# Gathering an MoE pair's tokens by an indirect transfer, with some weight slots doubled and two weights loaded later

## The chip, the cores and the metric

The kernel runs on one core of a Trainium2 chip. The metric is the device time of one execution in microseconds, as the median of several runs.

## The reference, cut to what matters

One decoder layer on 256 tokens of width 1024, in float32: an input projection, two groups of attention heads with a relative-position bias, an output projection, a hierarchical mixture of experts (32 experts in 4 groups, two experts of the best group for each token), and a gate (PLE) at the end.

```
h = rms_norm(x, attn_norm);  qa, ka, va, qb, kb, vb = split(h @ w_in)
x = x + concat(norm(swa(qa, ka, va, bias)), norm(moba(qb, kb, vb, bias))) @ w_out
h = rms_norm(x, ffn_norm)
group = argmax(h @ w_rg + b_rg);  top 2 experts of 8 in the group, with weights w
x = x + sum over the two experts e:  w_e * ((silu(h @ w_g[e]) * (h @ w_u[e])) @ w_d[e])
x = x + sigmoid(rms_norm(x, ple_norm) @ w_ple_gate) * rms_norm(p @ w_ple_proj, ple_out_norm)
```

Each expert has 6.3 MB of weights (gate 1024x512, up 1024x512, down 512x1024); all 32 are read, 201 MB.

## The kernel before, in words

Five engines run one program each, ordered by semaphores written out by hand. Tokens lie in two tiles of 128 (j = 0, 1).

**Start.** SP's queue loads x, then w_in (eight blocks), then w_out (four blocks of 1 MB, line 259). ScalarE (ACT) squares x, puts the bias by distance into a small table in DRAM (line 794) and reads it back as a 2 MB table of diagonals, in rows of 1 KB (line 797). Then ACT's program goes on with the squares of the first q, k and v (line 804), scales half of w_out (line 862) and runs the exponentials of the softmax (line 825). VectorE (DVE) adds the bias to the scores and takes maxima (line 1082). GpSimd (POOL) takes powers, scales the other half of w_out (line 341) and scales the probabilities (line 361). PE runs the input projection (line 412), scores (line 455), transposes of the probabilities (line 468), products with v (line 479), the output projection (line 498), the router's logits (line 519), and between them the transposes of p (line 601) and the projection of p (line 586). The router's ranks come from products with `member` (lines 593, 594, 608, 610).

**Loop over 16 pairs of experts.** A pair's weights are 12 slots of 1 MB in `ring`: 0 to 3 gate, 4 to 7 up, 8 to 11 down (two halves by two experts). For each expert of a pair, 64 token slots are kept; the two fill the 128 columns of a tile. DVE builds a 0/1 matrix `sel` (token by slot, line 1174) and PE gathers the tokens with it as a matrix product, 16 matmuls of 128x128 into two PSUM banks (line 623), which ACT copies to `xTe` (line 912). PE then runs gate and up (line 640) in four groups, ACT and DVE make silu(gate) * up, PE transposes that (line 665) and the weighted `sel` (line 671), runs down (line 654), and `mix` (line 679) spreads the result over the tokens, which DVE adds to x (line 1271). PE's order in `pair_step(previous)` weaves the four gate and up groups of this pair with the mixes of the previous pair and the gather of the next.

SP issues the load of a slot for the next pair when PE has read it (`slots_read`), slot by slot, in order:

```
for s in range(RING):
    sp.wait_ge(slots_read, RING * previous + (s + 1))
    sp.dma_start(ring[:, s, :], expert_slot(pair, s)).then_inc(slot_in[s], 16)
```

The loads of pair 0 are issued after the bias table has landed (slots 0 to 5) and after the input projection (6 to 11), since `w_in` lies in the second half of `ring`.

**End.** `w_ple_gate` (4 MB) lies in `pg_space`, which the attention used; SP loads it once the attention's last product with v is done (line 273), and GpSimd scales it in eight pieces (line 384). After the last pair PE transposes x (line 737) and multiplies by `w_ple_gate` (line 745); it waits for all eight scaled pieces first. ACT, DVE and SP finish and store.

## Time and profile before

| | us |
|---|---|
| median of 3 runs | 659.81 (659.43 to 661.83) |
| the profiled execution | 659.17 |
| its span | 656.7 |
| busy in the span: PE / DVE / ACT / POOL | 629.8 / 151.5 / 131.2 / 42.5 |
| bytes moved | 223.06 MB, mean 340 GB/s |
| share of PE in the chain that ended last | 88% |

The profile is one execution recorded by the hardware. A page gives busy time by engine, the span in 40 slices of 16.4 us, the DMA queues, and the chain of work that ended last; the trace behind it answers for single lines and stretches. "Idle" before an instruction is time its engine stood still, with what released it.

### The profile page before, as it was taken

How to read it: one execution, taken by the hardware profiler on the slowest of the kernel's cores; microseconds unless marked ns; L12 is line 12 of the kernel's file. 1: busy time of each engine (PE TensorE's matmuls, PEld its weight loads, DVE VectorE, ACT ScalarE, POOL GpSimd, SP SyncE). 2: the span in 40 equal slices, each digit the busy share in tenths (PEclk: the TensorE clock that was granted, in tenths of full speed). 3: DMA queues.
4: the chain of work that ended last, by engine and by line, in shares of the span. 5: the costliest groups of instructions: out<-in, count | busy, mean ns of one | idle time of the engine just before them, and what ended most of it. 6: DMA issues, size and time to landing. Idle time of an engine off the chain costs nothing.

```text
span 656.7 us, 7784 instructions
## 1 busy us (share of the span) xinstructions
PE 629.8 (96%) x2816; PEld 282.7 (43%) x2816; DVE 151.5 (23%) x339; ACT 131.2 (20%) x263; POOL 42.5 (6%) x47
## 2 busy tenths in 40 slices
PE   6994999989999999999999999999999999999897
PEld 3452465454343435343443435343443435353344
DVE  1034474370221120211111120211121120211222
ACT  2043535221401111120202111121202111110130
POOL 3022422022000000000000000000000000000000
PEclk9997999979999999999999999999999999999999
DMA  8997850819999999999999999999999999995001
GB/s 272 296 241 287 343 213 17 315 38 388 390 384 386 425 422 422 422 420 423 422 421 422 422 421 423 422 422 421 423 423 421 423 423 420 423 422 248 0 17 48
DMA packets 35226, 223.06 MB, mean 340 GB/s; under 512 B 3716, under 2 KB 6348, under 8 KB 10637
## 3 DMA queue, kind: packets, MB, share of 16 engines
q1 hardware_dynamic: 32768, 220.48, 83.3%
q10 hardware_dynamic: 2268, 2.24, 1.6%
q0 software_dynamic: 176, 0.17, 0.4%
q8 instruction: 8, 0.13, 0.1%
q14 instruction: 6, 0.04, 0.0%
HBM read 221.80 MB, written 1.07 MB: 339 GB/s over the span
## 4 chain that ended last, share of the span: by engine, by line
PE 88%; DMA 7%; DVE 2%; ACT 1%; issue 1%; POOL 1%; DVEq 0%; ACTq 0%; POOLq 0%
PE bank L640 35%; PE bank L654 17%; PE bank L679 10%; PE bank L623 9%; DMA pg_space<-bias_scratch 6%; PE bank L745 4%; PE bank L498 4%; PE bank L412 1%; PE bank L586 1%; PE bank L665 1%; PE bank L455 1%; PE bank L479 1%; PE bank L468 1%; DMA bias_scratch<-qn_space 1%; PE bank L671 1%
## 5 line engine op out<-in xcount | busy, mean ns | idle before, releaser
L640 PE MATMUL bank<-ring,wo_space 128*64 128x512 f32 x1024 | 232.8, 597 | 0.0
L640 PEld LDWEIGHTS bank<-ring,wo_space 128*64 128x64 f32 x1024 | 70.3, 137 | 144.0 <-issue 142.0
L654 PE MATMUL bank<-ring,wo_space 128*64 128x512 f32 x512 | 113.4, 595 | 0.8 <-issue 0.8
L1271 DVE TENSOR_TENSOR xs<-xs,bank 128x512 f32<-128x512 f32 x64 | 43.9, 687 | 160.0 <-PE bank L679 160.0
L679 PE MATMUL bank<-wo_space 128*128 128x512 f32 x128 | 67.3, 630 | 0.8 <-ACT wo_space L930 0.8
L654 PEld LDWEIGHTS bank<-ring,wo_space 128*64 128x64 f32 x512 | 37.7, 137 | 64.6 <-issue 62.7
L623 PEld LDWEIGHTS bank<-wo_space,qh_space 128*128 128x128 f32 x512 | 62.0, 192 | 7.7 <-issue 7.5
L623 PE MATMUL bank<-wo_space,qh_space 128*128 128x128 f32 x512 | 64.9, 275 | 0.1
L412 PE MATMUL bank<-ring,xo_space 128*128 128x512 f32 x96 | 46.4, 638 | 0.0
L1275 DVE COPY wo_space<-bank 128x512 f32<-128x512 f32 x16 | 11.1, 691 | 143.1 <-PE bank L654 143.1
L912 ACT COPY wo_space<-bank 128x512 f32<-128x512 f32 x32 | 18.8, 586 | 108.4 <-PE bank L623 108.4
L679 PEld LDWEIGHTS bank<-wo_space 128*128 128x128 f32 x128 | 20.4, 188 | 46.3 <-issue 45.5
L332 POOL TENSOR_TENSOR st<-st,neghalf 128x1 f32<-128x1 f32 (+1 forms) x7 | 4.3, 620 | 501.3 <-DVE st L1337 477.7
L920 ACT ACTIVATE wo_space<-bank 128x512 f32<-128x512 f32 x16 | 9.6, 597 | 109.9 <-PE bank L640 109.9
L1293 DVE TENSOR_TENSOR wo_space<-wo_space,bank 128x512 f32<-128x512 f32 x16 | 11.0, 687 | 82.0 <-PE bank L640 82.0
L498 PE MATMUL bank<-wo_space,xo_space 128*128 128x512 f32 x64 | 29.0, 598 | 0.7 <-ACT xo_space L844 0.7
L412 PEld LDWEIGHTS bank<-ring,xo_space 128*128 128x128 f32 x96 | 19.2, 206 | 24.2 <-issue 23.8
L930 ACT COPY wo_space<-bank 128x512 f32<-128x512 f32 x16 | 9.4, 586 | 100.0 <-PE bank L654 100.0
L745 PE MATMUL bank<-pg_space,ring 128*128 128x512 f32 (+1 forms) x80 | 27.9, 508 | 0.2 <-ACT ring L960 0.2
L924 ACT COPY wo_space<-bank 128x512 f32<-128x512 f32 x16 | 9.4, 586 | 81.2 <-PE bank L665 81.2
L745 PEld LDWEIGHTS bank<-pg_space,ring 128*128 128x128 f32 x80 | 15.1, 190 | 12.7 <-issue 11.5
L920 ACT ACT_TABLE_LOAD x15 | 19.2, 1283 | 0.8 <-issue 0.5
(165 smaller groups left out, 340.2 us busy)
## 6 DMA issues: line engine op xcount, KB each, us to landing
ring<-in_w_exp_gate SPq DMA_DIRECT2D x64, 1024.0 KB, 11.3
ring<-in_w_exp_up SPq DMA_DIRECT2D x64, 1024.0 KB, 10.8
ring<-in_w_exp_down SPq DMA_DIRECT2D x64, 1024.0 KB, 9.9
ring<-in_w_in SPq DMA_DIRECT2D x8, 768.0 KB, 15.9
wo_space<-in_w_out SPq DMA_DIRECT2D x4, 1024.0 KB, 35.5
pg_space<-in_w_ple_gate SPq DMA_DIRECT2D x1, 4096.0 KB, 13.8
pg_space<-bias_scratch ACTq DMA_DIRECT2D x1, 2048.0 KB, 36.3
xs<-in_x SPq DMA_DIRECT2D x2, 512.0 KB, 3.7
```

What stands on the lines that cost most here:

```text
L412: mm = pe.matmul(bank[:, 3 * j + n, :], xT[j][:, k, :], w_in_sb[:, k, n * 512:(n + 1) * 512], start=(k == 0), stop=(k == KD - 1))
L498: mm = pe.matmul(bank[:, PJ_BANKS[j][g][n], :], oT[j][:, g, i, :], w_out_sb[:, 4 * g + i, n * 512:(n + 1) * 512], start=(i == 0), stop=(i ...
L623: mm = pe.matmul(bank[:, k // 4, (k % 4) * P:(k % 4 + 1) * P], h[:, j, k * P:(k + 1) * P], sel[:, j, :, :].rearrange("p e s -> p (e s)"), ...
L640: mm = pe.matmul(bank[e * SLOTS:(e + 1) * SLOTS, 2 + part, :], xTe[:, 4 * half + k, e * SLOTS:(e + 1) * SLOTS], w[e][:, k, :], start=(half ...
L654: mm = pe.matmul(bank[e * SLOTS:(e + 1) * SLOTS, 6 + n, :], actT[:, 2 * half + m, e * SLOTS:(e + 1) * SLOTS], w[e][:, m, n * 512:(n + 1) * ...
L679: pe.matmul(bank[:, 4 * j + n, :], swT[:, j * P:(j + 1) * P], y_sb[:, n * 512:(n + 1) * 512], start=True, stop=True).then_inc(mix_mm, 1)
L745: mm = pe.matmul(bank[:, b, 0:width], xfT[:, j, k, :], w_pg[:, k, c0:c0 + width], start=(k == 0), stop=(k == KD - 1))
L912: actv.copy(xTe[:, 4 * b:4 * b + 4, :].rearrange("p k s -> p (k s)"), bank[:, b, :]).then_inc(xte_ready, 1)
L920: ACTF(silu, bank[:, 2, :], ACT.Silu).then_inc(silu_ready, 1)
L1271: V.tensor_tensor(xn, xn, bank[:, 4 * j + n, :], ALU.add).then_inc(mix_added, 1)
L1275: V.tensor_copy(y_sb[:, 512:1024], bank[:, 7, :]).then_inc(y1_ready, 1)
L1293: V.tensor_tensor(act, silu, bank[:, 3, :], ALU.mult).then_inc(act_ready, 1)
```

## The change

- **Gather.** Only the first pair is still gathered by the matrix product. For the others PE multiplies `sel` with a column of token numbers (`row_of_slot`: four matmul instructions), DVE turns this into row numbers (`find_rows`; an empty slot gets 512, out of bounds), GpSimd zeroes `x_slots` and fetches the rows of `h` from DRAM with an indirect transfer, and PE transposes the eight blocks into the same PSUM banks. For that SP writes `h` to DRAM (`h_rows`, two halves of 512 KB).
- **Slots.** Slots 7 to 11 have a second place each, used by odd pairs: slot 7 in `qn_space`, 8 to 11 in `pg_space`. For pair 1 these five are loaded before the loop. A load into them waits for the reading of two pairs before instead of one. Each engine's loop body on SP and PE now holds two pairs.
- **w_ple_gate** moves from `pg_space` to slots 8 to 11 of `ring` and is loaded last, in four pieces, after the last pair but one has been read; GpSimd scales each piece as it lands.
- **w_out** is issued after the bias table has landed: two blocks by SP, two by ACT, ahead of ACT's first squares. On GpSimd the scaling of w_out stands behind the first scaling of probabilities.
- **p** is transposed by PE before the last output projections, and copied by ACT ahead of the router's exponentials.

The diff, cut to its core:

```diff
-        w_pg = pg_space[:, :].rearrange("p (k n) -> p k n", k=KD)
+        w_pg = ring[:, 8:RING, :].rearrange("p s c -> p (s c)").rearrange("p (k n) -> p k n", k=KD)
...
+        def place(s, odd):
+            if s not in TWICE or not odd:
+                return ring[:, s, :]
+            if s == TWICE[0]:
+                return qn_space[:, :, :].rearrange("p a c -> p (a c)")
+            return pg_space[:, (s - 8) * SLOT:(s - 7) * SLOT]
...
 (SP)
-            for q in range(4):
-                g, u = q // 2, q % 2
-                sp.dma_start(w_out_sb[u * HD:(u + 1) * HD, 4 * g:4 * g + 4, :], wo[g, u]).then_inc(wout_in[q], 16)
             sp.wait_ge(bias_in, 16)
+            for g in range(2):
+                sp.dma_start(*w_out_half(g, 0)).then_inc(wout_in[2 * g], 16)
...
+            sp.wait_ge(h_ready, 2)
+            sp.dma_start(h_rows[0:P, :], h[:, 0, :]).then_inc(h_out, 16)
             sp.wait_ge(pv_mm, 4)
-            sp.dma_start(w_pg, t["w_ple_gate"][0].rearrange("(k p) n -> p k n", p=P)).then_inc(wpg_in, 16)
+            for s in TWICE[1:]:
+                sp.dma_start(place(s, True), expert_slot(1, s)).then_inc(landed(s, True), 16)
+            sp.wait_ge(logit_mm, 2)
+            sp.dma_start(place(TWICE[0], True), expert_slot(1, TWICE[0])).then_inc(landed(TWICE[0], True), 16)
             sp.wait_ge(h_ready, 4)
+            sp.dma_start(h_rows[P:2 * P, :], h[:, 1, :]).then_inc(h_out, 16)
...
+            def pair_loads(i, pair, odd):
                 for s in range(RING):
+                    sp.wait_ge(slots_read, RING * (i - (2 if s in TWICE else 1)) + (s + 1))
+                    sp.dma_start(place(s, odd), expert_slot(pair, s)).then_inc(landed(s, odd), 16)
...
+            sp.wait_ge(slots_read, RING * before_last + RING)
+            for c in range(4):
+                sp.dma_start(w_pg[:, 2 * c:2 * c + 2, :],
+                             t["w_ple_gate"][0].rearrange("(k p) n -> p k n", p=P)[:, 2 * c:2 * c + 2, :]).then_inc(wpg_in[c], 16)
 (GpSimd)
-            pool.wait_ge(gT_ready, 2)
-            for u in range(2):
-                pool.wait_ge(wout_in[2 + u], 16)
-            scale_w_out(4)
-            scale_w_out(5)
...
             probs_scaled(0, 0)
+            pool.wait_ge(gT_ready, 2)
+            for u in range(2):
+                pool.wait_ge(wout_in[2 + u], 16)
+            scale_w_out(4)
             probs_scaled(0, 1)
+            scale_w_out(5)
...
+            def rows_by_slot(i):
+                pool.wait_ge(gather_mm, 2 * i + 2)
+                pool.tensor_tensor(x_slots, zeros, zeros, ALU.mult).then_inc(rows_clear, 1)
+                pool.wait_ge(row_ready, i + 1)
+                pool.wait_ge(rows_clear, i + 1)
+                pool.sem_inc(rows_asked, 1)
+                pool.indirect_dma_start(x_slots, None, h_rows, bass.IndirectOffsetOnAxis(ap=token_row[:, 0:1], axis=0),
+                                        bounds_check=T - 1, oob_is_err=False).then_inc(rows_in, 16)
...
             for k in range(KD):
+                if k % 2 == 0:
+                    pool.wait_ge(wpg_in[k // 2], 16)
 (PE)
             probs_v(1, 1)
+            p_transposes()
             out_projection(1, 1, 0)
...
+            def row_of_slot(i):
+                pe.wait_ge(sel_ready, i + 1)
+                for j in range(NT):
+                    mm = pe.matmul(bank[:, 3, 0:1], sel[:, j, :, :].rearrange("p e s -> p (e s)"), token[:, j:j + 1],
+                                   start=(j == 0), stop=(j == NT - 1))
+                mm.then_inc(row_mm, 1)
...
+            def slot_transposes(i, b):
+                if b == 0:
+                    pe.wait_ge(rows_in, 16 * i)
+                for k in range(4):
+                    mm = pe.transpose(bank[:, b, k * P:(k + 1) * P], x_slots[:, (4 * b + k) * P:(4 * b + k + 1) * P],
+                                      ident[:, :])
+                mm.then_inc(gather_mm, 1)
...
 (PE, pair_step)
-                gate_or_up(i, 0, 0)
+                gate_or_up(odd, turn, i, 0, 0)
+                if has_next:
+                    row_of_slot(i + 1)
...
-                if has_next:
-                    gather(i + 1, range(4))
-                gate_or_up(i, 1, 1)
+                gate_or_up(odd, turn, i, 1, 1)
...
                 weight_transposes(i)
                 if has_next:
-                    gather(i + 1, range(4, 6))
+                    slot_transposes(i + 1, 0)
                 act_transposes(i)
                 if has_next:
-                    gather(i + 1, range(6, KD))
+                    slot_transposes(i + 1, 1)
 (ACT)
             actv.dma_start(bias, toeplitz).then_inc(bias_in, 16)
+            actv.wait_ge(bias_in, 16)
+            for g in range(2):
+                actv.dma_start(*w_out_half(g, 1)).then_inc(wout_in[2 * g + 1], 16)
...
             o_columns(1, 1)
+            actv.wait_ge(pp_mm, 1)
+            actv.copy(pT.rearrange("p k t -> p (k t)"), bank[:, 5, :]).then_inc(pp_out, 1)
 (DVE)
+            def find_rows(i):
+                dve.wait_ge(row_mm, i)
+                if not isinstance(i, int) or i > 1:
+                    dve.wait_ge(rows_in, 16 * i - 16)
+                V.tensor_scalar(token_row[:, :], bank[:, 3, 0:1], float(2 * T), None, ALU.add).then_inc(row_ready, 1)
...
                     select(i + 1)
+                    find_rows(i + 1)
```

## Rows read from the trace of the kernel before

**Rows 1.** The page's 40 slices: GB/s moved in each.
```profile
GB/s 272 296 241 287 343 213 17 315 38 388 390 384 386 425 422 422 422 420 423 422 421 422 422 421 423 422 422 421 423 423 421 423 423 420 423 422 248 0 17 48
```

**Rows 2.** Stretches: length, busy of PE, PEld, DVE, ACT, POOL; clock, DMA share, GB/s.
```profile
0.00:20.00 20.00, 14.91 (x35) 7.53 (x36) 3.17 (x7) 4.42 (x7) 5.86 (x17) 1.00 0.91 299
...
200.00:300.00 100.00, 100.00 (x474) 41.18 (x472) 17.49 (x29) 15.36 (x23) 0.00 (x0) 1.00 1.00 417
```

**Rows 3.** The chain in order of time: start us, us, what; within one pair.
```profile
248.88 1.78 PE bank L623 x16
...
254.61 0.89 PE bank L623 x8
255.98 0.89 PE bank L623 x8
256.88 7.03 PE bank L654 x32
...
286.53 7.03 PE bank L654 x32
```

**Rows 4.** Line 280's loads, 233 to 262 us, then 559 to 589.
```profile
DMA to landing us min/median/max: 7.4/10.1/12.1
...
DMA to landing us min/median/max: 9.3/11.9/13.9
```

**Rows 5.** The chain in order of time, at the start.
```profile
18.28 36.30 DMA pg_space<-bias_scratch
...
62.11 3.77 PE bank L412 x6
...
71.28 2.58 PE bank L412 x6
```

**Rows 6.** Timeline, 32 to 76 us: start, us, engine, line; [idle before <- releaser].
```profile
35.37 1.27 ACT L804 ACTIVATE pg_space<-bank,st 128x512 f32<-128x512 f32 x2 [22.73 <-PE bank L412]
...
42.58 4.26 ACT L862 ACTIVATE wo_space<-wo_space,gT 128x1024 f32<-128x1024 f32 x4 [0.88 <-DMA wo_space<-in_w_out]
...
54.65 1.13 DVE L1082 SCALAR_TENSOR_TENSOR pg_space<-bank,f_h,pg_space 128x128 f32<-128x128 f32 x4 [11.36 <-DMA pg_space<-bias_scratch]
...
44.08 2.82 PE L455 MATMUL bank<-kT_space,qh_space 64*128 64x128 f32 x32
...
60.99 1.12 PE L468 MATMUL bank<-ident,pg_space 128*128 128x128 f32 x4 [8.75 <-POOL pg_space L361]
```

**Rows 7.** The page's DMA queues: packets, MB, share of 16 engines' span.
```profile
q10 hardware_dynamic: 2268, 2.24, 1.6%
```

**Rows 8.** Timeline, 118 to 139 us.
```profile
119.24 3.70 PE L498 MATMUL bank<-wo_space,xo_space 128*128 128x512 f32 x8 [0.69 <-ACT xo_space L844]
...
135.15 3.75 PE L586 MATMUL bank<-wo_space,v_space 128*128 128x512 f32 x4 [2.40 <-ACT v_space L906]
...
137.45 0.19 DVE L1224 TENSOR_TENSOR member<-ra 128x32 f32<-128x32 f32 x1
...
138.69 0.47 PE L608 MATMUL bank<-member,before 128*128 128x32 f32 x2
```

**Rows 9.** The chain in order of time, first and second pair.
```profile
143.78 10.45 PE bank L640 x48
...
174.80 3.58 PE bank L640 x16
```

**Rows 10.** DMA issues by line: count, KB each, median us to landing.
```profile
r_bias<-in_b_router_expert POOLq DMA_DIRECT2D x1, 16.0 KB, 9.2
```

**Rows 11.** Timeline of the end and of line 384; last row from the DMA issues.
```profile
610.69 7.09 PE L654 MATMUL bank<-ring,wo_space 128*64 128x512 f32 x32 [0.83 <-issue]
...
623.50 3.60 PE L745 MATMUL bank<-pg_space,ring 128*128 128x512 f32 x8
...
143.07 9.16 POOL L384 TENSOR_SCALAR pg_space<-pg_space,gT 128x1024 f32<-128x1024 f32 x8 [11.59 <-DVE n_i L1259]
...
out<-ring SPq DMA_DIRECT2D x3, 256.0 KB, 2.0
```

More of the change, by code:

```diff
@@ L23 @@
 I32 = mybir.dt.int32
+U32 = mybir.dt.uint32
 ALU = mybir.AluOpType
@@ L69, in build_program @@
     RING = 12
+    TWICE = range(7, RING)
     SLOT = 2048
@@ L176, in build_program @@
         slot_in = [sem(f"slot_in{s}") for s in range(RING)]
-        wpg_in, wpp_in, p_in = sem("wpg_in"), sem("wpp_in"), sem("p_in")
+        wpg_in = [sem(f"wpg_in{c}") for c in range(4)]
+        wpp_in, p_in = sem("wpp_in"), sem("p_in")
         attn_in, gain_in, tbl_in, route_in = sem("attn_in"), sem("gain_in"), sem("tbl_in"), sem("route_in")
@@ L215, in expert_slot, with w_out_half, slot_of, landed @@
             return v[bass.ds(pair, 1), e, half].rearrange("i p c -> p (i c)")
-        def slot_of(s):
-            return ring[:, s, :].rearrange("p (k n) -> p k n", k=4 if s < 8 else 2)
+        def w_out_half(g, u):
+            rows = t["w_out"][0].rearrange("(g u i d) n -> g u d i n", g=2, u=2, i=4)
+            return w_out_sb[u * HD:(u + 1) * HD, 4 * g:4 * g + 4, :], rows[g, u]
+        def place(s, odd):
[4 more added lines that the diff above has]
+            return pg_space[:, (s - 8) * SLOT:(s - 7) * SLOT]
+        def slot_of(s, odd):
+            return place(s, odd).rearrange("p (k n) -> p k n", k=4 if s < 8 else 2)
+        def landed(s, odd):
+            return odd_slot_in[s] if odd and s in TWICE else slot_in[s]
         def interleaved(a, half):
@@ L521, in logits, with p_transposes @@
                 mm.then_inc(logit_mm, 1)
+            def p_transposes():
+                pe.wait_ge(p_in, 16)
+                for k in range(KP):
+                    for j in range(NT):
+                        mm = pe.transpose(bank[:, 5, (2 * k + j) * P:(2 * k + j + 1) * P],
+                                          p_sb[:, j, k * P:(k + 1) * P], ident[:, :])
+                mm.then_inc(pp_mm, 1)
             pe.wait_ge(xt_ready, 2)
@@ L644, in gate_or_up, with down @@
                             mm.then_inc(slots_read, 1)
-            def down(i, half):
+            def down(odd, turn, i, half):
                 if half == 0:
                     pe.wait_ge(actt_ready, i + 1)
-                w = [weights(i, 2, half, e) for e in range(2)]
+                w = [weights(odd, turn, i, 2, half, e) for e in range(2)]
                 for m in range(2):
@@ L713, in pair_step @@
                 for half in range(2):
-                    down(i, half)
+                    down(odd, turn, i, half)
                 if not has_next:
@@ L717, in pair_step @@
                         mix(i, j, 0)
-            gather(0, range(4))
-            gather(0, range(4, KD))
+            gather_first(0)
+            gather_first(1)
             pe.wait_ge(pp_out, 2)
-            pair_step(None, True)
+            pair_step(None, False, 0, True)
             pe.wait_ge(swt_ready, 1)
```

109 lines of the change are left out of this document (63 added, 46 removed).

## The prediction

> **What bounds the kernel now.** I read the page's bandwidth slices first, then the stretch table, then the chain in order of time, then the landing times of the expert loads. The slices show three parts: uneven traffic to slice 10, a flat 385 to 425 GB/s to slice 36, almost nothing after [rows 1]. In the flat part PE is busy 100.00 of 100 us and the DMA engines 1.00 [rows 2]: both look full, and the change takes work from PE only, so which of them has room decides. The chain shows a pair of experts every 286.53 - 256.88 = 29.65 us, all on PE [rows 3]. The landing times answer: from issue to landing took 10.1 us in the median of one pair and 11.9 us eleven pairs later [rows 4], with the minimum and the maximum up by 1.9 and 1.8 as well. The queue grows by 0.165 us a pair, so DMA needs 29.65 + 0.165 = 29.82 us for the 12 slots that PE uses in 29.65. That is 2.485 us a slot (1,048,576 bytes, 422 GB/s), or 29.82 x 16 / 1536 = 0.311 us for one 8 KB packet on one engine. PE is the pacemaker only because 12 slots lay loaded when the loop began. Work taken from PE uncovers DMA 0.2 us further on. What can be won is what starts the loop earlier or moves bytes to times when DMA is free.
>
> **Start: bias table ahead of w_out.** The bias table lands at 18.28 + 36.30 = 54.58 us [rows 5]; DVE had stood idle for 11.36 us for it. Its scores were there long before: PE starts them at 44.08 [rows 6], a quarter of the 2.82 us is enough for the first softmax, so DVE could start at 44.9 instead of 54.65, 9.75 us earlier. When does the table land without w_out beside it? In the first 20 us 299 GB/s moved 6.0 MB [rows 2] of 7.5 MB that lie ahead (x, w_in, small tables); 1.5 MB at 422 GB/s end at 23.6 us. The table is 2048 packets of 1 KB; ACT's queue, nearly all of it this table, spent 1.6% of 16 engines' span on 2268 packets [rows 7], 0.074 us each, so 128 packets per engine take 9.5 us: landing at 33 to 35 us. The change makes ACT wait for this landing and issue two w_out transfers before its first squares, which ran at 35.37 [rows 6]; behind them stand the q and k sums, hence every score. Landing at 33 delays nothing, at 35 with some 1 us of issuing about 0.7 us: I take 0.5 us. The first w_out halves (2.1 MB, 5 us and 2 us of latency) land at about 42 us, when ACT scaled them before, too (42.58, 4.26 us [rows 6]). PE had idled 8.75 us before 60.99 and then ran six projection instructions in 3.77 us where six more took 2.58 [rows 5, 6]: without the hole PE reaches this point 8.7 us and another 1.2 us earlier. Both chains meet at about -9.7 us. GpSimd's two w_out scalings now stand between the softmax scalings, 1.1 us each (as w_ple_gate's, 9.16 for eight [rows 11]); its gaps there and the next 2.6 us of PE hide them; uncovered they cost up to 1.1 us, as a bound. The slot loads behind w_out on SP are wanted 80 us later.
>
> **Start: transposes of p.** Today projection of p begins at 135.15, at half pace (3.75 us for four), and the rank product behind it at 138.69, though its operand was there at 137.64. Moved ahead, the transposes fall into PE's wait before 119.24 (0.69 us idle [rows 8]; four of this shape are half of eight in 0.89 [rows 3]); projection then runs at 132 to 134, and the rank product starts 1.0 us earlier. ACT's copy of p moves ahead of the router's exponents, whose weights wait for PE's rank products anyway; uncovered it costs under 1 us. The start sums to -9.7 + 0.5 - 1.0 = -10.2: the first pair begins at 143.78 - 10.2 = 133.6 [rows 9].
>
> **Loop, PE.** The gather leaves: 1.78 + 0.89 + 0.89 = 3.56 us a pair [rows 3]. Added: two row products (four instructions) and eight transposes, of the gather's 128x128 shape, twelve times 0.89 / 8 = 1.34 us, and about 0.3 us of waiting, as ACT now copies tokens just ahead of actT. PE's pair falls to 29.65 - 3.56 + 1.34 + 0.3 = 27.7 us, below DMA's 29.82. DVE's new wait for the row product ends some 4 us into a pair, before the first mix it must add; behind it stand only those additions. GpSimd clears the rows (1,024 columns) and asks for them; PE wants them 18.5 us into the pair (the piece at 254.61 [rows 3], less the 1.78 us that leave, after a start at 234.3), some 13 us after they are asked for. The slowest small transfer of GpSimd's queue landed in 9.2 us under full load [rows 10]; I cost this latency at nothing, and each microsecond beyond 13 costs one per pair.
>
> **Loop, DMA.** Each gather moves up to 32 rows of 4 KB a pair on average (512 choices over 16 pairs). The trace has no indirect transfer. Spread evenly this is 32 x 0.311 / 2 / 16 = 0.31 us a pair; if all 128 rows moved, or eight rows fell on the fullest engine, 8 x 0.155 = 1.24 us. A gain is excluded, as bytes are added. I take 0.62 us, a row charged like a full weight packet, the packet next to it in the trace. By the Trainium skill (DMA: Bandwidth & Descriptors, The descriptor swizzle) engines own blocks of four partitions, so the filled slots at the head of each expert's 64 would load half of the engines twice; no run here shows it so far. That would be the 0.62 us as well, instead of the 0.31 us of an even spread.
>
> **Loop, order.** Five of pair 1's slots are now loaded before the loop, four in the place of w_ple_gate's 4 MB and one more, with 1 MB of h rows written; DMA moves 17 GB/s in slice 7 and 38 in slice 9 [rows 1], so this hides; the second half of h is written by about 128, and the first gather is asked for after 138. Once the first pair runs, the seven others take 17.4 us, and SP then waits, in order, for pair 1's first group: DMA idles from about 133.6 + 3.7 + 17.4 = 154.7 to 166.3, so the head start is taken up there. Pair 1 begins 174.80 - 143.78 - 3.56 + 1.34 + 0.3 = 29.1 us after pair 0, its first group is read a third of 10.45 us and a little later, 3.6 [rows 9]: 133.6 + 32.7 = 166.3. From there 14 pairs x 12 slots x 2.485 = 417.5 us, 14 gathers 8.7 us, 2 us of latency (an output block lands in 2.0 [rows 11]) and 1 us of a second small gap: the last expert slot lands at 595.5. PE alone would have read it later than that only if its pair took over 29.2 us.
>
> **End.** w_ple_gate follows: 4 x 2.485 = 9.9 us, then GpSimd's two last scalings, 2 x 9.16 / 8 = 2.3 us [rows 11], and 0.2 us: 607.9. PE is ready before: half of the down group (3.5 us) after 595.5 and the 5.7 us that lie between it and the gate products today (610.69 + 7.09 to 623.50 [rows 11]) make 604.7. So PE waits 3.2 us, and after an idle of this kind runs slower for a while: 1.9 us, by the 3.75 us that p's four products took at 135.15 against half of it. From 623.50 to the end are 33.2 us. Span: 607.9 + 1.9 + 33.2 = 643.0, against 656.7. The profiled execution took 659.17, 2.5 more than its span, and the median of the runs is 0.6 above that: 643.0 + 3.1 = 646.1 us.
>
> **Rivals.** (a) *The gather costs twice as much*, 1.24 us a pair: 14 x 0.62 = 8.7 more, 654.8. For it: nothing in the trace says that empty slots are free. (b) *The table lands at 36 to 45 us*, each microsecond past 34.5 moving everything: 647 to 656, middle 652. Against it: 0.074 us a packet. (c) *DMA has room*: at the 425 GB/s of the best slice [rows 1] a pair takes 29.6 and the end comes 3 us earlier; if PE bounded, the last down group would end at 133.6 + 29.1 + 15 x 27.7 = 578.2 and the total be 578.2 + 5.7 + 33.2 + 3.1 = 620.2. Against it: landing times that only grow. The Trainium skill (DMA: Bandwidth & Descriptors, Where 436 GB/s comes from) puts the fabric's ceiling at 435 GB/s, which would make it an estimated 28.9 us a pair and 13 us less; the growing queue speaks against it. (d) *Slower: rows crowd on few engines.* If the 32 rows went to two engines, 16 x 0.155 = 2.5 us a pair on the engine that every slot must wait for: 14 x 1.9 = 26 us more, 672. It decides from 1.9 us a pair (twelve rows on one engine) on. (e) *The table is no faster alone*, the change's other promise unkept: it lands at 54.6, ACT's squares come 54.6 + 1 - 35.4 = 20.2 us late, and 646.1 - 0.5 + 20.2 = 665.8.
>
> **How the numbers follow.** Forecast 0.52, (a) 0.16, (b) 0.12, (c) 0.10, (d) 0.07, (e) 0.03. The forecast's own range is 641 to 650 (0.31 us a gather to half of (a)). 8 in 10 reach from 636, well into (c), to 657, the end of (a) and (b). A difference under 0.5% (3.3 us) can't be told from none here. Faster than 656.5: all of the forecast and (c), most of (a) and (b), 0.82; slower than 663.1: (d) and (e), 0.10; between, 0.08.
>
> **What would show it.** Bias landing before 36 us and the first softmax at 45 to 46; first pair at 133 to 135; pairs of 28 us first and over 30 at the end, with PE idle on weight slots from about pair 9 on; DMA idle some 12 us in pair 0; last expert slot near 596; PE waiting for GpSimd's scaling ahead of the gate products. Wrong, if PE waits for the rows, if pairs stay at 27.7 to the end, or if landing times of the slots jump when gathers run.

## The result and the profile after

The kernel after takes 657.98 us in the median of 20 runs (653.02 to 661.20), the kernel before 659.84 in 20 runs beside it: a ratio of 0.9951, interval [0.9929, 0.9973]: a gain of 1.9 us. Forecast were 646.1 us, in 636 to 657, and a gain of 13.7. Two later sets of rounds on other chips gave 0.9929 [0.9900, 0.9958] and 0.9942 [0.9913, 0.9970]. The profiled execution took 654.75 us, its span is 652.6 (before: 656.7).

First the page: its GB/s slices, the row of GpSimd's queue that gathers, the chain's shares by engine.
```profile
GB/s 274 324 265 411 388 16 126 358 159 301 135 315 422 421 420 423 419 420 422 420 422 419 423 419 421 421 421 420 421 422 420 423 420 423 420 420 419 196 16 48
...
q0 software_dynamic: 2336, 2.05, 1.3%
...
PE 50%; DMA 40%; ACT 3%; DVE 2%; SPq 2%; issue 2%; POOL 1%; DVEq 0%; ACTq 0%; POOLq 0%
```
Against [rows 1] the flat part begins three slices later, at slice 13: slices 9 to 12, the first pairs of the loop, are now the uneven ones. From there on the engines move 421 GB/s, and the chain, which lay on PE throughout the pairs [rows 3], lies on DMA for 40% of the span.

The start, in the timeline (start us, us, engine, line; idle before it and its releaser), answers to [rows 5, 6, 8].
```profile
17.59 0.41 ACTq L880 DMA_DIRECT2D pg_space<-bias_scratch  x1
31.17 1.44 ACTq L883 DMA_DIRECT2D wo_space<-in_w_out  x2
...
33.44 1.26 ACT L890 ACTIVATE pg_space<-bank,st 128x512 f32<-128x512 f32 x2 [21.72 <-PE bank L472]
...
42.88 4.27 ACT L948 ACTIVATE wo_space<-wo_space,gT 128x1024 f32<-128x1024 f32 x4 [3.11 <-DMA wo_space<-in_w_out]
...
50.50 0.66 PE L528 MATMUL bank<-ident,pg_space 128*128 128x128 f32 x4 [0.19 <-POOL pg_space L398]
...
127.89 0.64 PE L671 MATMUL bank<-member,before 128*128 128x32 f32 x2 [2.40 <-DVE member L1310]
...
129.30 5.65 PE L686 MATMUL bank<-wo_space,qh_space 128*128 128x128 f32 x32
134.88 3.65 PE L719 MATMUL bank<-ring,wo_space 128*64 128x512 f32 x16
```
The bias table is there at 31.17, where ACT goes on to issue w_out, instead of 54.58; PE transposes the first probabilities at 50.50 instead of 60.99; the first pair starts at 134.88 instead of 143.7. The gather of pair 0 takes 5.65 us (3.84 in e5 below): PE had idled 2.40 us before 127.89, and the granted clock was 0.62 from 124 to 136.

The loop's first two pairs: PE and DVE, then the loads that SyncE issues.
```profile
158.85 5.42 PE L655 MATMUL bank<-wo_space,v_space 128*128 128x512 f32 x12
164.86 3.65 PE L719 MATMUL bank<-ring,wo_space 128*64 128x512 f32 x16 [0.60 <-issue]
171.68 1.01 PE L695 MATMUL bank<-token,wo_space 128*128 128x1 f32 x4 [3.16 <-DVE wo_space L1260]
172.55 3.76 PE L758 MATMUL bank<-wo_space 128*128 128x512 f32 x4
176.25 4.25 PE L719 MATMUL bank<-ring,wo_space 128*64 128x512 f32 x16
...
202.62 0.61 PE L695 MATMUL bank<-token,wo_space 128*128 128x1 f32 x4
...
165.51 0.16 DVE L1399 TENSOR_TENSOR st<-st 128x2 f32<-128x2 f32 x1 [5.83 <-ACT wo_space L1023]
...
168.15 2.48 DVE L1409 SCALAR_TENSOR_TENSOR xo_space<-xo_space,st,gB 128x1024 f32<-128x1024 f32 x2
170.55 0.42 DVE L1268 TENSOR_TENSOR wo_space<-wo_space,weight 128x256 f32<-128x256 f32 x1
171.20 0.42 DVE L1260 TENSOR_TENSOR wo_space<-iota,wo_space 128x256 f32<-128x256 f32 x1 [0.23 <-DVE wo_space L1268]
...
168.67 12.90 SPq L309 DMA_DIRECT2D ring<-in_w_exp_gate  x4
```
This is where the gain went. L695 is PE's new row product; it needs the 0/1 matrix `sel` of pair 2, which DVE's select (L1260) writes. On DVE the select stands behind the normalisation of p (from 165.51), which stands behind the p projection (L655) that ends on PE just ahead of pair 1. So PE waits 3.16 us, and the second gate group (L719 at 176.25), which frees slots 2 and 3, ends at 180.5. SyncE issues pair 2's first four loads over 12.90 us. The stretches (columns as in [rows 2]) show what the DMA engines do in that time.
```profile
156.00:160.00 4.00, 4.00 (x17) 1.40 (x14) 0.69 (x1) 0.58 (x1) 0.00 (x0) 1.00 0.67 274
160.00:164.00 4.00, 4.00 (x10) 1.52 (x9) 0.00 (x0) 2.35 (x6) 0.00 (x0) 1.00 0.00 0
164.00:168.00 4.00, 3.40 (x17) 1.26 (x16) 1.10 (x7) 3.17 (x6) 0.00 (x0) 1.00 0.00 0
168.00:172.00 4.00, 0.84 (x6) 0.32 (x2) 3.29 (x5) 0.77 (x1) 0.00 (x0) 0.83 0.52 170
172.00:176.00 4.00, 4.00 (x8) 1.71 (x7) 0.84 (x2) 0.00 (x0) 1.06 (x1) 0.50 0.90 363
176.00:180.00 4.00, 4.00 (x17) 1.24 (x16) 0.69 (x1) 0.00 (x0) 0.00 (x0) 0.81 0.06 19
180.00:184.00 4.00, 4.00 (x18) 1.21 (x16) 0.69 (x1) 0.60 (x1) 0.00 (x0) 1.00 0.53 176
```
The first gap, 158.5 to 170, was forecast, as 154.7 to 166.3. The second, 175.5 to 182.5, was not; ahead of it the granted clock is 0.50, the lower of its two levels, so that L758 and L719 take 3.76 and 4.25 us instead of the 1.96 and 3.65 of e1 below.

Late pairs: the chain in order of time, with PE's first group of a pair and the transfer it waits for.
```profile
489.72 3.67 PE bank L719 x16
493.53 0.33 SPq L309
494.13 25.95 DMA ring<-in_w_exp_gate
520.22 3.67 PE bank L719 x16
...
550.65 3.67 PE bank L719 x16
...
581.12 3.67 PE bank L719 x16
```
The timeline of the end, GpSimd's first scaling of w_ple_gate and PE's first products with it:
```profile
608.48 2.21 POOL L444 TENSOR_SCALAR ring<-ring,gT 128x1024 f32<-128x1024 f32 x2 [51.42 <-DMA ring<-in_w_ple_gate]
...
618.21 5.18 PE L828 MATMUL bank<-ring 128*128 128x512 f32 x8 [2.70 <-POOL ring L444]
```
A pair takes 30.47 us here ((581.12 - 489.72) / 3), with PE waiting on a weight slot: it frees a slot, and 26 us later the next load into it lands. In [rows 3] it was 29.65, on PE. The first piece of w_ple_gate is there at 608.5; PE waits 2.70 us and runs eight products in 5.18 us instead of 3.60 [rows 11].

### The profile page after: what moved, and what is told of

Its sections match the earlier page's. It is cut to its first block, busy times and chain, and to the rows that moved or that the text cites. A ratio compares the mean times of both kernels' runs of the same rounds, so it can differ in the third digit from the quotient of the medians.

```text
span 652.6 us, 7289 instructions
## 1 busy us (share of the span) xinstructions
PE 610.0 (93%) x2516; PEld 253.9 (39%) x2516; DVE 152.1 (23%) x354; ACT 129.2 (20%) x263; POOL 86.5 (13%) x79
## 3 DMA queue, kind: packets, MB, share of 16 engines
q0 software_dynamic: 2336, 2.05, 1.3%
## 4 chain that ended last, share of the span: by engine, by line
PE 50%; DMA 40%; ACT 3%; DVE 2%; SPq 2%; issue 2%; POOL 1%; DVEq 0%; ACTq 0%; POOLq 0%
DMA ring<-in_w_exp_gate 31%; PE bank L719 20%; PE bank L733 8%; PE bank L828 5%; PE bank L558 4%; PE bank L758 4%; DMA ring<-in_w_ple_gate 3%; DMA pg_space<-bias_scratch 2%; DMA wo_space<-in_w_out 2%; SPq L327 1%; PE bank L515 1%; PE bank L539 1%; DMA bias_scratch<-qn_space 1%; PE bank L686 1%; PE bank L655 1%
## 5 line engine op out<-in xcount | busy, mean ns | idle before, releaser
L719 PE MATMUL bank<-ring,wo_space 128*64 128x512 f32 x960 | 233.8, 599 | 11.5 <-DMA ring<-in_w_exp_gate 10.0
L719 PEld LDWEIGHTS bank<-ring,wo_space 128*64 128x64 f32 x960 | 71.6, 137 | 166.1 <-issue 158.6
L758 PE MATMUL bank<-wo_space 128*128 128x512 f32 x128 | 68.9, 643 | 0.8 <-ACT wo_space L1016 0.8
L733 PE MATMUL bank<-pg_space,wo_space 128*64 128x512 f32 x256 | 57.6, 596 | 4.7 <-issue 3.6
L733 PE MATMUL bank<-ring,wo_space 128*64 128x512 f32 x256 | 57.6, 596 | 4.0 <-issue 2.8
L428 POOL TENSOR_TENSOR wo_space<-zero 128x1024 f32<-128x1024 f32 x15 | 28.4, 1894 | 216.3 <-PE bank L704 202.9
L998 ACT COPY wo_space<-bank 128x512 f32<-128x512 f32 x32 | 18.8, 589 | 146.7 <-PE bank L704 140.7
L432 POOL DMA_INDIRECT wo_space<-h_rows,token_row x15 | 15.7, 1045 | 175.0 <-DVE token_row L1368 175.0
L758 PEld LDWEIGHTS bank<-wo_space 128*128 128x128 f32 x128 | 21.1, 194 | 35.5 <-issue 35.5
L733 PEld LDWEIGHTS bank<-pg_space,wo_space 128*64 128x64 f32 x256 | 20.7, 137 | 36.4 <-issue 36.4
L733 PEld LDWEIGHTS bank<-ring,wo_space 128*64 128x64 f32 x256 | 20.2, 137 | 36.1 <-issue 35.6
L828 PE MATMUL bank<-ring 128*128 128x512 f32 (+1 forms) x80 | 29.5, 530 | 2.9 <-POOL ring L444 2.7
L1016 ACT COPY wo_space<-bank 128x512 f32<-128x512 f32 x16 | 9.4, 585 | 109.4 <-PE bank L733 109.4
L719 PE MATMUL bank<-qn_space,wo_space 128*64 128x512 f32 x64 | 29.2, 599 | 0.0
L828 PEld LDWEIGHTS bank<-ring 128*128 128x128 f32 x80 | 15.7, 199 | 16.6 <-issue 11.8
```

What stands on the lines that cost most here:

```text
L428: pool.tensor_tensor(x_slots, zeros, zeros, ALU.mult).then_inc(rows_clear, 1)
L432: pool.indirect_dma_start(x_slots, None, h_rows, bass.IndirectOffsetOnAxis(ap=token_row[:, 0:1], axis=0), bounds_check=T - 1, oob_is_err=F ...
L719: mm = pe.matmul(bank[e * SLOTS:(e + 1) * SLOTS, 2 + part, :], xTe[:, 4 * half + k, e * SLOTS:(e + 1) * SLOTS], w[e][:, k, :], start=(half ...
L733: mm = pe.matmul(bank[e * SLOTS:(e + 1) * SLOTS, 6 + n, :], actT[:, 2 * half + m, e * SLOTS:(e + 1) * SLOTS], w[e][:, m, n * 512:(n + 1) * ...
L758: pe.matmul(bank[:, 4 * j + n, :], swT[:, j * P:(j + 1) * P], y_sb[:, n * 512:(n + 1) * 512], start=True, stop=True).then_inc(mix_mm, 1)
L828: mm = pe.matmul(bank[:, b, 0:width], xfT[:, j, k, :], w_pg[:, k, c0:c0 + width], start=(k == 0), stop=(k == KD - 1))
```

## The experiments

Two numbers of each profile divide the time: when the first pair starts, and how long the span runs on from there. The forecast had 133.6 and 643.0 - 133.6 = 509.4. The ratio is to the kernel before, run beside each kernel on the same chip; e1 to e13 ran in four groups of four, in the order of the table, on four chips. Of these chips the kernel after itself ran on the last two only (e0, e0b). The second and the fourth group share two kernels, and there the ratio of one kernel differs by 0.007 (e9, e9b) and 0.009 (e6, e6b): ratios from different chips are not compared to better than 1% here. The two last columns are of one profiled execution each.

| kernel | ratio [95%] | median us | first pair at | from there to the end |
|---|---|---|---|---|
| before | 1 | 659.84 | 143.71 | 513.0 |
| after | 0.9951 [0.9929, 0.9973] | 657.98 | 134.88 | 517.7 |
| e1 select first | 0.9881 [0.9850, 0.9911] | 652.31 | 138.98 | 509.7 |
| e2 rows spread | 0.9875 [0.9846, 0.9905] | 652.56 | 138.75 | 514.0 |
| e3 no rows | 0.9862 [0.9819, 0.9905] | 651.27 | 139.89 | 509.2 |
| e4 w_out first | 1.0071 [1.0036, 1.0107] | 666.77 | 148.88 | 516.8 |
| e5 before, w_out late | 0.9802 [0.9777, 0.9828] | 648.62 | 133.06 | 512.6 |
| e6 gate by piece | 0.9804 [0.9766, 0.9842] | 647.42 | 133.31 | 511.5 |
| e7 order | 0.9810 [0.9778, 0.9843] | 649.23 | 135.82 | 512.6 |
| e9 scale late | 0.9880 [0.9841, 0.9919] | 654.85 | 136.00 | 517.1 |
| e0 after again | 0.9929 [0.9900, 0.9958] | 656.62 | 132.27 | 513.3 |
| e12 fill gap | 0.9904 [0.9870, 0.9938] | 654.58 | 137.40 | 514.9 |
| e11 select and fill | 0.9818 [0.9788, 0.9849] | 648.34 | 134.90 | 507.0 |
| e10 all | 0.9737 [0.9693, 0.9780] | 644.02 | 134.73 | 503.2 |
| e0b after again | 0.9942 [0.9913, 0.9970] | 656.91 | 137.86 | 516.6 |
| e9b scale late | 0.9948 [0.9918, 0.9978] | 657.35 | 133.81 | 517.1 |
| e6b gate by piece | 0.9893 [0.9854, 0.9932] | 653.12 | 133.82 | 510.8 |
| e13 all, rotated | 0.9714 [0.9690, 0.9739] | 641.65 | 133.00 | 503.6 |

**e1, the select ahead of p's normalisation.** Pair 1's weighing and pair 2's select move to the front of DVE's block; the loop's first step goes on without them.
```diff
+            choose_slots(0, True)     # weigh(1), select(2)
             dve.wait_ge(pp_out, 5)
             dve.wait_ge(ple_in, 16)
...
-            with dve.Fori(0, before_last) as previous:
+            pair_step(0, True, True)
+            with dve.Fori(1, before_last) as previous:
```


> One edit: on VectorE pair 1's products of one-hots and weights and the select of pair 2 go ahead of the normalisation of p (nine instructions that end at 170.6 us in the profile after); nothing is left out. Theory W (the lost time is a wait in pair 1: TensorE's new product, the row of each slot, waits 3.16 us for that select, and its mix and second gate group follow at the low clock, so slots 2 and 3 are read at 180.4 instead of six microseconds earlier, while the DMA engines have nothing else to fetch): the product starts near 168.5, slots 2 and 3 are read near 174.5, the last expert slot lands near 599.5 instead of 605.4, and the time falls by 5 to 6 us, ratio to the kernel after near 0.991 and to the kernel before near 0.987. Theory Q (the lost time is the order of SyncE's queue: the doubled slots of pair 2 stand behind slots 0 to 6 of pair 2, and the idle time of the DMA engines ahead of pair 1's first read is what was lost, whatever the wait does): the wait goes, the idle time between 156 and 168 stays, and the time falls by less than 1 us.

Timeline of e1, PE and SyncE, pair 1:
```profile
168.97 3.65 PE L719 MATMUL bank<-ring,wo_space 128*64 128x512 f32 x16 [0.60 <-issue]
172.55 0.61 PE L695 MATMUL bank<-token,wo_space 128*128 128x1 f32 x4
173.02 1.96 PE L758 MATMUL bank<-wo_space 128*128 128x512 f32 x4
174.91 3.65 PE L719 MATMUL bank<-ring,wo_space 128*64 128x512 f32 x16
...
172.77 6.87 SPq L309 DMA_DIRECT2D ring<-in_w_exp_gate  x4
```
The wait is gone, the clock stays up, the four loads go out over 6.87 instead of 12.90 us: 6.03 us less. The stretches show the second gap of the DMA engines: in the kernel after, in e1, and in e0, an execution of the kernel after in which the clock stayed up behind the wait.
```profile
175.00:183.00 8.00, 8.00 (x28) 2.16 (x28) 1.71 (x3) 0.60 (x1) 0.00 (x0) 0.84 0.23 63
...
179.00:181.00 2.00, 2.00 (x10) 0.59 (x10) 0.69 (x1) 0.24 (x1) 0.00 (x0) 1.00 0.83 252
...
172.00:178.00 6.00, 6.00 (x28) 1.84 (x26) 0.91 (x2) 0.60 (x1) 0.00 (x0) 1.00 0.43 141
```
Against 421 GB/s the DMA engines lose 8 x (1 - 63 / 421) = 6.8 us there in the kernel after, 0.8 in e1 and 4.0 in e0. From the first pair to the end e1 runs 509.7 us, the forecast's 509.4; that they are so close is in part luck, as its first piece of w_ple_gate is scaled 2.7 us later than forecast and its tail, at full pace, is 2.4 us shorter.

The ratio is 0.9881, where theory W said 0.987. This alone shows nothing: e2 and e3, which keep the wait, have 0.9875 and 0.9862 on the same chip, with overlapping intervals, and the kernel after did not run there. That the time follows is shown by e11 and e12 below, which ran on one chip and differ by this edit alone: 0.9818 against 0.9904, with intervals apart, 5.7 us. With this pair and the profile, theory W is shown.

**e7, e12, e11: filling the first gap.** e7 rotates all pairs' order on SyncE; e12 moves only pair 2's doubled slots ahead; e11 is e1 and e12 together.
```diff
-            with sp.Fori(0, PAIRS // 2 - 1) as turn:
-                pair_loads(turn * 2 + 2, turn * 2 + 2, False)
-                pair_loads(turn * 2 + 3, turn * 2 + 3, True)
+            pair_loads(turn * 2 + 2, turn * 2 + 2, False, singles)    # e7, in the loop
+            pair_loads(turn * 2 + 3, turn * 2 + 3, True, doubled)
+            pair_loads(turn * 2 + 3, turn * 2 + 3, True, singles)
+            pair_loads(turn * 2 + 4, turn * 2 + 4, False, doubled)
...
+            pair_loads(2, 2, False, TWICE)          # e12
+            pair_loads(2, 2, False, range(TWICE[0]))
+            pair_loads(3, 3, True)
+            with sp.Fori(0, PAIRS // 2 - 2) as turn:
+                pair_loads(turn * 2 + 4, turn * 2 + 4, False)
+                pair_loads(turn * 2 + 5, turn * 2 + 5, True)
```


> One edit: in SyncE's program the doubled slots 7 to 11 of pair i+1 are issued behind slots 0 to 6 of pair i, ahead of slots 0 to 6 of pair i+1 (pair 15 as before); pair 1's own five head-start loads stay. Nothing is left out. Theory Q (the DMA engines are idle from 158 to 168 because SyncE's order leaves nothing to fetch, though five slots of pair 2 stand free since pair 0's last read): they fetch pair 2's slots 7 to 11 in that time, the gap shrinks by 8 to 10 us, the last expert slot lands 8 to 10 us earlier or until TensorE's own pace of 28.14 us a pair takes over, and the time falls by 6 to 9 us, ratio to the kernel after near 0.988. Theory W alone (the loss is only the wait in pair 1, the first idle time costs nothing since the transfers that fill it are needed later anyhow): the time falls by under 2 us.

> One edit: SyncE issues the doubled slots 7 to 11 of pair 2 ahead of pair 2's slots 0 to 6, right behind pair 1's; all later pairs keep the order of the kernel after. Nothing is left out. Theory Q in its narrow form (only the gap between pair 0's last and pair 1's first read is to be filled, and TensorE meets its slots in the old order afterwards): the DMA engines run on to 170 instead of 158, the last expert slot lands 9 to 11 us earlier, TensorE's last pair ends as much earlier, ratio to the kernel after near 0.985. Theory W alone: under 2 us.

> Both edits of the gap: the select of pair 2 ahead of the normalisation of p, and pair 2's doubled slots ahead of its slots 0 to 6. If both gaps lose time by themselves (theories W and Q together), the gains add up: 5 to 6 and 9 to 11 us, near 643 us at a start of 139, 0.977 of the kernel after; the DMA engines are then idle for under 5 us between the first read and the last slot. If one gap hides the other, the sum stays within 2 us of the larger one.

Stretches of e12, of 12 us each:
```profile
156.00:168.00 12.00, 11.38 (x42) 4.16 (x40) 0.69 (x1) 4.11 (x10) 0.09 (x1) 1.00 1.01 423
168.00:180.00 12.00, 8.85 (x28) 3.38 (x25) 5.92 (x14) 2.77 (x3) 1.06 (x1) 0.76 0.93 381
180.00:192.00 12.00, 12.00 (x48) 3.51 (x46) 1.37 (x2) 0.60 (x1) 0.00 (x0) 0.95 0.61 236
192.00:204.00 12.00, 11.59 (x60) 5.27 (x58) 2.12 (x4) 3.58 (x6) 1.88 (x1) 1.00 0.49 203
```
The gap is filled, 423 GB/s from 156 to 168, and comes back: the engines move 236 and 203 GB/s from 180 to 204, where they wait for slots that PE has not read. e12 brought 0.0025 against the kernel after on its chip (1.7 us, within the intervals), as theory W alone said. e11 brought 0.0111 (7.3 us), of which 5.7 us is the select, far from the 14 to 17 of both theories together. e7's last slots landed early (w_ple_gate's first piece was scaled 463.3 us after the first pair, 473.6 in the kernel after), but the expert work on PE ended only 0.7 us earlier by the same count; of the 5.1 us that its profile gains from the first pair to the end 4.5 lie in the tail, where w_ple_gate was there in time. What it brings to the median stays open, as the kernel after did not run on its chip.

**e2 and e3: what a row costs.**
```diff
-            pool.iota(iota[:, :], [[1, SLOTS]], base=1, channel_multiplier=0,
+            pool.iota(iota[:, :], [[1, 16], [16, 4]], base=1, channel_multiplier=0,    # e2
...
-            ... float(2 * T), None, ALU.add).then_inc(row_ready, 1)
+            ... float(4 * T), None, ALU.add).then_inc(row_ready, 1)    # e3
```


> One edit: GpSimd's iota numbers the 64 columns of an expert so that the first 16 ranks lie on columns 0, 4, 8 and so on instead of on columns 0 to 15; the same rows are gathered, to other partitions of the slots. In the profile after a pair takes 30.47 us where the DMA engines set the pace, 0.62 to 0.65 more than its 12 MB alone. Theory R (the cost is rows that crowd on a part of the 16 engines, chosen by the partition a row goes to): spread out they cost half, a pair takes near 30.15, 14 pairs save 4 to 4.5 us, ratio to the kernel after near 0.993. Theory F (the cost is a fixed one for each indirect transfer or row, wherever the row lands): a pair stays at 30.47 and the time within 0.5 us.

> Left out: the tokens of pairs 1 to 15, whose computed rows are all moved beyond the table's bound, so that GpSimd's transfer is issued and completes but fetches no row (these experts compute on what the slots held). Every instruction stays. Theory R and theory F on rows (the 0.62 us of a pair are the bytes of its rows, 30 rows of 4 KB): a pair takes 29.83 to 29.85 us, as the expert weights alone took before, 14 pairs save 8.5 to 9 us, ratio to the kernel after near 0.986. Theory I (the cost is the issue and the descriptors of the transfer, not its rows): a pair stays near 30.47 and the time within 1 us.

The same row of the page's queues in e3:
```profile
q0 software_dynamic: 2336, 0.18, 0.6%
```
Over the four last DMA-paced pairs a pair took 29.90 us in e3, 30.33 in e2, and 30.48, 30.38 and 30.60 in three executions of the kernel after. So the rows are what costs (0.48 to 0.70 us a pair), not the issue; theory I falls. Spreading them gave 0.05 to 0.27 us, less than theory R's 0.31 and hardly above the spread of the control: it stays open whether they crowd. The packets of the rows took (1.3 - 0.6)% of 16 engines' span, an estimated 0.007 x 652.6 / 15 = 0.30 us a pair from rounded shares; why a pair grows by about twice that is not shown. e3's time fell by less than the 8.5 to 9 us of its theory: from the first pair to the end it needs 4.1 us less than e0. In its profile PE waits 3.41 us for the last scaling and runs the eight gate products in 5.40 us, so part of what the loads won is lost in the tail.

**e4 and e5: the reorder of w_out by itself.** e4 undoes it in the kernel after; e5 makes the same edit the other way in the kernel before, with GpSimd's scalings of w_out spread as after.
```diff
+            for g in range(2):                    # e4, on SyncE
+                for u in range(2):
+                    sp.dma_start(*w_out_half(g, u)).then_inc(wout_in[2 * g + u], 16)
             sp.wait_ge(bias_in, 16)
-            for g in range(2):
-                sp.dma_start(*w_out_half(g, 0)).then_inc(wout_in[2 * g], 16)
```


> One part undone: the four quarters of w_out are issued from SyncE ahead of the bias table's chain, as before the change, and ScalarE no longer waits to issue half of them. Theory of the prediction (the reorder brings 9.7 us on the path of the bias table): the table lands near 41 instead of 31.1, the first pair starts 9 to 10 us later, the last expert slot lands 9 us later, and the time rises by 8.5 to 9.5 us, ratio to the kernel after near 1.014; with the kernel after 0.995 of before this is slower than before. Rival (the expert transfers set the end and swallow the head start of the first pair): the first pair starts 9 us later, the end by less than 3 us.

> The kernel before with one part of the change alone: w_out behind the bias table, half of it issued by ScalarE, and GpSimd's scaling of its second half spread between the probabilities as in the kernel after. The gather by TensorE's products and everything else stays. Theory of the prediction (10 us of the path of the bias table): the first pair starts near 134 instead of 143.8, and since TensorE sets the pace of this kernel's pairs, the end follows: 650 us, ratio to the kernel before near 0.985. Theory L (ScalarE's scaling of w_out, moved into the path by this reorder, waits for transfers that land late: 3.1 us in the profile after, 6.1 to 6.9 in the three other runs of kernels with the reorder): the first pair starts near 138 to 139, 655 us, ratio near 0.992.

e5's first pair and two later ones, in the timeline:
```profile
133.06 10.52 PE L641 MATMUL bank<-ring,wo_space 128*64 128x512 f32 x48
...
216.51 7.09 PE L655 MATMUL bank<-ring,wo_space 128*64 128x512 f32 x32
246.16 7.09 PE L655 MATMUL bank<-ring,wo_space 128*64 128x512 f32 x32
```
e4 is 0.012 to 0.014 (8 to 9 us) above the kernel after's three ratios, which are from other chips; its first pair starts 9.0 to 10.1 us later than in e1 to e3 on its own. Its table landed at 56.7, 37.8 us after it was asked for, not near 41 as expected. e5 won 0.0198 (13.1 us) against the kernel before on the same chip. Its first pair starts at 133.06 (forecast for the whole change: 133.6), 10.65 us earlier than before; where the other 2.4 us of the median come from is not shown. It keeps the old pair of 29.65 us. From the first pair to the end it needs 512.6 us, the kernel before 513.0, the kernel after 513.3 to 517.7. On e5's chip e9, which is as fast as the kernel after by e9b and e0b below, took 0.0078 (5.2 us) more than e5. So **what the change gains lies ahead of the first pair; the rest of it (the gather, the doubled slots and the late w_ple_gate together), though it takes 29.65 - 28.14 = 1.5 us a pair from PE, gives the time from there on nothing or costs up to 5 us.** Without the wait it does give something: 509.7 us in e1, 507.0 in e11.

**e6 and e6b: the tail.**
```diff
-            pe.wait_ge(wpg_scaled, KD)
             gate_products(0, range(4))
...
+                    if block == 0:
+                        pe.wait_ge(wpg_scaled, k + 1)
```


> One edit: TensorE's first eight products of the gate wait for each scaled chunk of w_ple_gate instead of for all eight; nothing is left out. In the profile after TensorE waits 2.70 us for GpSimd's last chunk and the eight products take 5.18 us against 2.7 us at full pace. Theory of the prediction's tail (this wait and the clock that falls with it are on the path): the products start as the pieces come, the wait goes and with it up to 1.5 us of the slow pace, the time falls by 2.5 to 4 us, ratio to the kernel after near 0.995. Rival (the last chunk, scaled at 618, still stands at the end of the eight products, and the next block needs all of them): the time falls by less than 1 us.

> The gate's first products waiting chunk by chunk, again, beside the kernel after. In its first profile the stretch from the last expert sum to the end was 32.7 us against 37.1 us after. Theory of the tail: 4 to 4.5 us less than the kernel after on the same chip. Rival: the larger difference of its first run, 8 to 9 us, was real: then something else in this kernel is faster too.

e6, timeline:
```profile
611.97 3.60 PE L830 MATMUL bank<-ring 128*128 128x512 f32 x8
```
No wait, full pace. From the last expert sum to the end e6b takes 32.7 us, the kernel after 37.1 in its first profile and 35.6 in e0 and e0b, where the eight products took 3.70 us. Against the kernel after on the same chip e6b is 0.0049 faster (3.2 us), as the tail's theory had it but for 1 us, though the intervals still overlap. The larger difference of e6 did not come back on this chip.

**e9, e0, e9b, e0b: does w_out's landing set the start?** ACT's wait in front of L948 was 3.11 us in the profile after and 6.1 to 6.9 in e1 to e3, which also started 4 to 5 us later.
```diff
-            for u in range(2):
-                actv.wait_ge(wout_in[u], 16)
-            for k in range(4):
-                actv.mul(w_out_sb[:, k, :], ...)
             exps(0, 0)
             exps(0, 1)
             prob_columns(0, 0)
+            for u in range(2):
+                actv.wait_ge(wout_in[u], 16)
+            scale_w_out((0, 1))
             exps(0, 2)
             prob_columns(0, 1)
+            scale_w_out((2, 3))
```


> One edit: ScalarE scales its four chunks of w_out behind the exponentials of the first two groups, two chunks at a time, instead of ahead of them; nothing is left out. Theory L (the first pair starts at 139 to 140 rather than at 134 because ScalarE stands 6 to 7 us in front of w_out's transfers while the first maxima are ready near 47): the exponentials start near 47 instead of 51.2, and the first pair 3 to 5 us earlier; the time falls by 3 to 4.5 us, ratio to the kernel after near 0.994. Rival (the scaling itself, 4.27 us on ScalarE, only moves to a later place on the same path): the time stays within 1 us.

> The kernel after, unchanged, beside the kernels that edit it and the kernel before in one set of rounds. Its time varied from 653 to 661 us in 20 runs, and between two sets of rounds the ratios of edits moved by as much as the edits were to bring, so they need it on the same chip. Theory L (w_out's landing moves the start from run to run): a ratio of 0.993 to 0.997 to the kernel before as in the first set, and a first pair near 139 if w_out lands late, near 135 if early. Rival: it lies at 0.985, and the small edits bring less than their ratios seemed to say.

> The kernel after, unchanged, as the control of the next three on their chip: 0.992 to 0.996 of the kernel before.

> ScalarE's scaling of w_out behind its first exponentials, again, beside the kernel after. In the first run of this kernel the exponentials started at 45.0 without a wait, and TensorE's stretch up to 98 us was that of an execution of the kernel after in which w_out landed early. Theory L: the median falls by 2 to 4 us against the kernel after, since the late landings no longer count. Rival: under 1 us, because the late landings are rarer than the profiles suggest.

e9, timeline: the first exponential.
```profile
44.99 0.40 ACT L911 ACTIVATE pg_space<-pg_space,negm 128x128 f32<-128x128 f32 x1 [6.28 <-DVE negm L1181]
```
The exponentials start as soon as the maxima are there (44.99 for the expected 47), yet e9b is as fast as e0b (0.9948 and 0.9942). Theory L's gain is not there. A late start also has other causes: e0b waited only 1.96 us for w_out (e0 2.03) and still began its first pair at 137.86. It had asked for the bias table 2 us later (19.56 against 17.47 in e0), and PE ran 16 products of the output projection in 8.81 us (7.11 in e0), in a stretch with a granted clock of 0.84. e0 itself was an execution in which the clock stayed up in pair 1 as well: the same wait, but 1.96 and 3.65 us behind it.
```profile
169.06 0.61 PE L695 MATMUL bank<-token,wo_space 128*128 128x1 f32 x4 [3.16 <-DVE wo_space L1260]
169.53 1.96 PE L758 MATMUL bank<-wo_space 128*128 128x512 f32 x4
171.43 3.65 PE L719 MATMUL bank<-ring,wo_space 128*64 128x512 f32 x16
```
It needed 513.3 us from the first pair to the end. By these single executions the wait alone costs 513.3 - 509.7 = 3.6 us, and the low clock that follows it another 3: 516.6 - 513.3 = 3.3 in e0b. In the profile after it is 4.4, of which 1.5 are its eight gate products at the end (5.18 for 3.70), behind a second wait.

**e10 and e13: the best version.** e10 holds e1, e2, e6, e9 and e12; e13 has e7's order in place of e12's.

> All edits together: the select first, the gap filled, the rows spread over the slot columns, ScalarE's scaling of w_out behind its first exponentials, the gate's first products waiting chunk by chunk. Nothing is left out. By the sum of the theories 5 to 6, 9 to 11, 2.5, 3 and 3 us off the kernel after: 633 to 637 us, 0.962 of the kernel before. By TensorE's own pace (14 pairs of 28.14 us behind pair 1 at 170) the pairs end near 594 at the earliest, and the gain stops there: 632 us.

> Everything of the combined kernel, but with the rotated order of all pairs' loads (doubled slots of pair i+1 ahead of slots 0 to 6 of pair i+1) instead of the filled first gap. Theory Q for all pairs: with the wait of pair 1 gone, the last expert slot lands 10 us before that of the combined kernel's 595 to 598 at equal start, and the time is 4 to 8 us below the combined kernel's, 0.964 of the kernel before. Rival: as in the first run of that order, TensorE then waits for slots 0 to 6 in every pair, and the end comes no earlier than in the combined kernel, 0.974.

Both beat both kernels: 0.9737 and 0.9714, where the kernel after has 0.9929 and 0.9942 on their chips. e13's stream ends early, w_ple_gate's first piece is scaled at 587.20 (598.20 in e10), but PE's last expert sum ends at 604.0 against 605.2, with a start 1.7 us earlier: the rival holds. Its waits of PE from 300 to 600 us (us in all, times, longest) show where the head start went, to pairs whose first slots are late:
```profile
PE bank L729 <- DMA ring<-in_w_exp_gate: 11.7, 7, 2.1
```
e10 stayed some 8 us above the sum of its theories; e9 and e12 by themselves had brought nothing or little, and e2 is unsettled.

## Why the prediction was wrong, step by step

**The step that failed is "Loop, order", its "1 us of a second small gap".** That step followed the slots and SyncE, and took pair 1 as long as a pair before less its gather. It did not ask who stands ahead of DVE's select of the next pair, on which the new row product makes PE wait. "Loop, PE" named only DVE's wait for the product, the other direction. The second gap measured 6.8 us: a wait of 3.16 us on PE and, in this execution, a low clock behind it made slots 2 and 3 be read 6.03 us late, in a loop whose end DMA sets. Without the wait (e1) it measured 0.8 us, and the sum comes out, 509.7 for 509.4, in part by luck, as said under e1. The forecast had let the loop and the end bring 513.0 - 509.4 = 3.6 us; in the profile after they cost 4.7.

**The start was mis-sized, not misread.** The table landed at 31.1 (33 to 35 forecast); ACT's wait, taken at 0.5 us, was 3.11. The first pair began at 134.88 for 133.6; other executions of the kernel after began at 132.27 and 137.86. The sum for the profiled execution: 643.0 + 1.3 (start) + 8.3 (first pair to end) = 652.6. The median of the runs lies 5.4 us above this span where 3.1 was allowed: the forecast carried over from the kernel before that the median lies 0.6 us above the profiled execution; here it lies 3.2 above, with spans of the 20 runs from 650.9 to 658.8.

**What held.** The pair on PE: 28.14 us for 27.7 (two row products 28.14 apart, 169.06 and 197.20 in e0). The pair on DMA: 8.7 / 14 + 29.82 = 30.44 forecast, 30.47 measured, and e3 shows that the rows are the difference, 0.48 to 0.70 for the 0.62 us taken. The size held; no run shows the reason given for it, a row as costly as a full packet or half of the engines loaded twice. That DMA and not PE sets the end: rival (c) is out, the slots move 421 GB/s, as before. The end: 3.2 and 1.9 us forecast, 2.70 and 1.58 measured (in e0 and e0b the products kept their full pace). By the Trainium skill (DMA: Bandwidth & Descriptors, The descriptor swizzle) the filled slots would load half of the engines twice. No run decides it: e2, which should have won half of 0.62 us a pair by that, won 0.05 to 0.27.

**The rivals.** None names the mechanism. (a) and (b) come near the time by other causes, which e3 (0.48 to 0.70 us a pair, not 1.24) and the landing at 31.1 exclude.

## What to carry to other kernels

When a change gives an engine a new operand from another engine, list for each pass, the first two above all, what stands in the producer's program ahead of it: prologue work left between two loop steps can delay every consumer. Where DMA set the pace, slots read 6 us late were time lost, while the 1.5 us a pair won on PE brought nothing; a gap filled with early loads came back later, because the loads then waited for free buffers. And a reorder that only shortens the start can be worth more than the rest of a change: time it alone.

## What the runs showed of the hardware

- Twelve profiles have the wait of 3.15 to 3.26 us in pair 1, with the same instructions ahead of it. In the 4 us behind it the granted clock was 1.00 in three (e0, e3, e6b), 0.70 and 0.71 in two (e6, e9b) and 0.50 in seven; between e0 and e0b that is some 3 us of time. What decides it is not shown.
- Rows left out still have packets: GpSimd's queue had 2336 with and without rows, 176 in the kernel before, which has no gather. They took little time: 0.6% of the span (0.18 MB) without rows, 0.4% (0.17 MB) without the gather, an estimated 0.002 x 649.1 / 15 = 0.09 us a pair from rounded shares; with rows it was 1.3% (2.05 MB).
- The bias table, 2048 packets of 1 KB, landed in 13.55 us without w_out beside it and in 36.30 with it [rows 5] (37.8 in e4), though w_out's 4 MB are but 10 us of DMA at 421 GB/s.
